# Row-sum strips and the fifth key block's strips at the second unit of a head pair

## What was changed

The values product is split into ranges of key blocks, and the row sums have their own function. In pairs 4 to 15 of each layer, the fifth block's strips are issued one unit later, between the odd unit's scores and its turn. The row-sum strips of every pair are issued behind the odd unit's turn. VectorE's `take_att` of a pair is issued one unit later, behind the odd unit's maximum and inverse, with one more wait for its own last product. No arithmetic changes.

```diff
--- before.py
+++ after.py
@@ -863,16 +863,20 @@
                         i = pe.transpose(out, prob[u % 2][:, c * P:(c + 1) * P], ident)
                     i.then_inc(pt_p.sem, 1)
 
-                def values(v):
-
-                    tt = v // 4
-                    w(pe, pt_a, l, 2 * v + 2)
-                    if v >= 2:
-                        w(pe, at_v, l, v - 1)
-                    if 2 * v in MOD_TURNS:
-                        pe.wait_ge(mod_ev, MODT * l + 4 + 4 * MOD_TURNS[2 * v])
-                    nk = 5 if tt < NS else 1
-                    for c in range(nk):
+                def chunks_of(v):
+
+                    return 5 if v // 4 < NS else 1
+
+                def values(v, c0, c1):
+
+                    tt, nk = v // 4, chunks_of(v)
+                    if c0 == 0:
+                        w(pe, pt_a, l, 2 * v + 2)
+                        if v >= 2:
+                            w(pe, at_v, l, v - 1)
+                        if 2 * v in MOD_TURNS:
+                            pe.wait_ge(mod_ev, MODT * l + 4 + 4 * MOD_TURNS[2 * v])
+                    for c in range(c0, c1):
                         for a in range(2):
                             if tt == PROMPT:
                                 val = vv[:, PROMPT, DH * a:DH * a + DH]
@@ -882,7 +886,11 @@
                                 val = v_cache[:, DH * a:DH * a + DH]
                             i = mm(ps[a * DH:(a + 1) * DH, 6 + v % 2, 0:P], val, turned(2 * v + a)[:, c * P:(c + 1) * P],
                                    c, nk)
-                    i.then_inc(pv_p.sem, 1)
+                    if c1 == nk:
+                        i.then_inc(pv_p.sem, 1)
+
+                def spread_sums(v):
+
                     w(pe, rc_v, l, v + 1)
                     for a in range(2):
                         sums = recip[:, 2 * v + a:2 * v + a + 1].broadcast_to([P, DH])
@@ -905,16 +913,23 @@
                 for u in range(NU):
                     if u + 2 < NU:
                         score(u + 2)
+                    v = u // 2 - 1
+                    late = HQ // 2 <= v < NS * HQ // 2
+                    if late and u % 2 == 1:
+                        values(v, 4, chunks_of(v))
                     turn_probs(u)
-                    if u >= 2 and u % 2 == 0:
-                        values(u // 2 - 1)
+                    if v >= 0 and u % 2 == 0:
+                        values(v, 0, 4 if late else chunks_of(v))
+                    if v >= 0 and u % 2 == 1:
+                        spread_sums(v)
                     if u == NS * HQ + 1:
                         w(pe, hr_g, l, hr_g.per)
                         gate_ret(0)
                     if u in MOD_TURNS:
                         w(pe, at_v, l, u // 2 - 1)
                         mod_group(l, MOD_TURNS[u], 6 + (u // 2) % 2)
-                values(NU // 2 - 1)
+                values(NU // 2 - 1, 0, chunks_of(NU // 2 - 1))
+                spread_sums(NU // 2 - 1)
 
                 w(pe, pv_p, l, NU)
                 def state_product(n):
@@ -1849,6 +1864,8 @@
                     w(V, pv_p, l, 2 * v + 2)
                     if v % 4 == 0:
                         w(V, hr_g, l, 2 * (v // 4) + 2)
+                    if v >= 1:
+                        w(V, at_v, l, v)
                     step.do(V.tensor_copy(recip_t, ps[:, 6 + v % 2, P:2 * P]))
                     TT(out=attT[:, v % 4, tok(v // 4)], in0=ps[:, 6 + v % 2, 0:P], in1=recip_t, op=ALU.mult
                        ).then_inc(at_v.sem, 1)
@@ -1858,8 +1875,8 @@
                     row_max(u)
                     if u >= 3 and u % 2 == 1:
                         invert_sums((u - 3) // 2)
-                    if u >= 4 and u % 2 == 0:
-                        take_att((u - 4) // 2)
+                    if u >= 5 and u % 2 == 1:
+                        take_att((u - 5) // 2)
                 take_att(NU // 2 - 2)
                 invert_sums(NU // 2 - 1)
                 take_att(NU // 2 - 1)
```

## What the kernel has to compute

```python
def one_block(qi):
    s = jnp.einsum('bqhgd,bkhd->bhgqk', qi, k, preferred_element_type=jnp.float32) * scale
    p = jax.nn.softmax(s, axis=-1).astype(v.dtype)
    return jnp.einsum('bhgqk,bkhd->bqhgd', p, v)

o = lax.map(one_block, qb)
```

## Baseline

| | before |
|---|---|
| median of three runs | 2254.87 us (2249.12 to 2256.53) |
| the profiled execution's time | 2252.73 us |
| its span | 2250.9 us |
| TensorE matmul busy | 2044.6 us (91%) |
| TensorE weight load busy | 1657.8 us (74%) |
| VectorE busy | 1340.7 us (60%) |
| ScalarE busy | 836.6 us (37%) |
| TensorE's share of the chain that ended last | 85% |

### Profiler output for the unedited kernel

One profiled execution on the slowest core, in us unless ns is written; L12 is line 12 of the kernel. 1 busy time (PEld: TensorE's weight loads), 2 busy tenths in 40 slices (PEclk: granted clock), 3 DMA queues, 4 the chain that ended last, 5 costly groups with the idle time before them and its releaser, 6 DMA issues.

```text
span 2250.9 us, 27337 instructions
## 1 busy us (share of the span) xinstructions
PE 2044.6 (91%) x11199; PEld 1657.8 (74%) x11199; DVE 1340.7 (60%) x1791; ACT 836.6 (37%) x1050; POOL 262.0 (12%) x210
## 2 busy tenths in 40 slices
PE   4999899999999869999789999999999994999991
PEld 2687555699998658888547765648999984888881
DVE  2486345444454568888668843553354454888893
ACT  2225521200011247888432454121001212778771
POOL 2142010200000210000112401010000000001002
PEclk8999999999999869999889999999999995999996
DMA  9224710312314479999632244021312324899984
GB/s 348 81 113 171 268 42 1 113 38 75 128 42 168 171 298 406 410 412 403 261 136 79 104 199 151 10 75 38 113 38 94 124 85 159 334 412 408 417 331 159
DMA packets 95151, 417.17 MB, mean 185 GB/s; under 512 B 7545, under 2 KB 9641, under 8 KB 64177
## 3 DMA queue, kind: packets, MB, share of 16 engines
q1 hardware_dynamic: 71376, 331.89, 38.2%
q0 software_dynamic: 18864, 65.62, 7.8%
q10 hardware_dynamic: 4784, 17.87, 2.0%
HBM read 378.85 MB, written 36.50 MB: 185 GB/s over the span
## 4 chain that ended last, share of the span: by engine, by line
PE 85%; DVE 8%; ACT 3%; DMA 2%; issue 2%; POOL 0%; SPq 0%; DVEq 0%; POOLq 0%; ACTq 0%
PE ps L718 75%; PE ps L863 2%; PE ps L730 2%; PE ps L1176 1%; DMA work<-in_x_sample_dram 1%; ACT work L1441 1%; PE ps L1187 1%; DVE work L1781 1%; DVE k_low L1801 1%; DVE q_stacked L1796 1%; PE ps L928 1%; DVE work L1787 0%; DMA ring_lo<-y_dram,slots_u 0%; PE ps L773 0%; PE ps L1093 0%
## 5 line engine op out<-in xcount | busy, mean ns | idle before, releaser
L2177 DVE TENSOR_TENSOR expert_low<-ring_lo,expert_high 128x2048 fp32r<-128x2048 f32 x172 | 386.3, 2286 | 3.6 <-ACT expert_high L1576 3.6
L1576 ACT ACTIVATE expert_high<-ring_lo 128x2048 fp32r<-128x2048 f32 x172 | 326.3, 1914 | 108.9 <-PE ps L718 92.9
L718 PE MATMUL ps<-ring_lo,hT 128*128 128x512 f32 (+1 forms) x800 | 323.0, 560 | 14.0 <-ACT work L1487 5.4
L718 PEld LDWEIGHTS ps<-ring_lo,hT 128*128 128x128 f32 x800 | 151.4, 193 | 162.1 <-issue 157.2
L718 PE MATMUL ps<-expert_high,x_high 128*128 128x512 f32 x512 | 207.8, 406 | 9.2 <-DVE expert_low L2177 9.2
L718 PE MATMUL ps<-expert_high,x_low 128*128 128x512 f32 x512 | 202.6, 396 | 0.0
L718 PE MATMUL ps<-expert_low,x_high 128*128 128x512 f32 x512 | 201.2, 393 | 0.0
L1514 ACT ACTIVATE work<-ps 128x640 f32<-128x640 f32 x48 | 33.9, 706 | 441.6 <-PE ps L718 441.6
L718 PE MATMUL ps<-h_hi,w_hi 128*128 128x320 f32 x768 | 175.1, 309 | 2.7 <-POOL h_lo L2335 2.7
L718 PE MATMUL ps<-h_hi,slot_rounded 128*128 128x320 f32 x768 | 175.1, 309 | 0.0
L718 PE MATMUL ps<-h_lo,w_hi 128*128 128x320 f32 x768 | 174.9, 309 | 0.0
(11 more groups left out here) (303 smaller groups left out, 3700.3 us busy)
## 6 DMA issues: line engine op xcount, KB each, us to landing
ring_lo<-in_w_up_dram SPq DMA_DIRECT2D x64, 1024.0 KB, 8.0
ring_lo<-in_w_gate_dram SPq DMA_DIRECT2D x54, 1024.0 KB, 7.9
ring_lo<-in_w_down_dram SPq DMA_DIRECT2D x54, 1024.0 KB, 8.2
ring_lo<-in_w_in_dram SPq DMA_DIRECT2D x26, 2048.0 KB, 8.0
ring_lo<-in_w_mod_dram SPq DMA_DIRECT2D x24, 2048.0 KB, 12.5
y_dram<-branch ACTq DMA_DIRECT2D x32, 512.0 KB, 8.2
work<-in_w_down_dram SPq DMA_DIRECT2D x10, 1024.0 KB, 8.2
work<-in_w_gate_dram SPq DMA_DIRECT2D x10, 1024.0 KB, 8.2
```

Source lines behind the costliest of these rows:

```text
L718: return pe.matmul(out, lhsT, rhs, start=(k == 0), stop=(k == n - 1))
L1576: A(e_high[n % HIGH], e_raw[n % RAW], ACT.Copy).then_inc(ec_a.sem, 1)
L2177: TT(out=e_low[n % RAW], in0=e_raw[n % RAW], in1=e_high[n % HIGH].bitcast(F32), op=ALU.subtract).then_inc(el_v.sem, 1)
```

## Measured

The edit hardly moved the run time (+0.22%).

The changed kernel takes 2258.54 us (median of nine runs, 2255.07 to 2262.25) against 2253.72 us for the kernel before (nine runs, 2249.12 to 2257.35). The ratio is 1.0022 with a 95% interval of 1.0012 to 1.0032: slower, by 4.8 us between the medians (2.7 to 7.2 us by the interval).

A forecast was written before the change was run, and what follows sets the result against it. TensorE was taken to bound the attention sweep, with ScalarE setting 1.60 us of each 4.42 us pair. Savings of 0.15 us in 32 pairs, 4.8 us, led to 2250 us, with a range of 2244 to 2255.5 us.

The forecast's parts named there:

- The row sums in the wait behind the odd turn: Row-sum strips moved behind the odd turn: 0.32 us leaves TensorE's own stretch, 0.30 us idle there; pair saves likely 0.15 us.
- the switch: On TensorE in the attention sweep, a change between kinds of work was said to show 0.17 us of idle weight load.
- The split of the fifth block: Fifth block's strips moved behind the odd unit's scores: stays within part two, removes nothing, adds one switch of 0.17 us.
- VectorE's take, one unit later: VectorE's take in the sweep moves to when its inputs have just come and no engine waits soon; counted as nothing.
- The slower ending: Each pair pays two or three more 0.17 us switches and sums no longer fit: 0.2 us more, 2261 us; slower 0.06.

## Looking back

### Why the prediction was wrong

I had predicted 2250 us, with a range of 2244 to 2255.5 us; the changed kernel took 2258.54 us, 4.8 us more than before. The main cause is the split of the values product. The fifth block's strips alone, of 64 stationary columns, between scores and turn, of 128 columns, make two more changes of the stationary operand's width in each of pairs 4 to 15. TensorE's weight load stood idle for 0.19 us ahead of the strips and for 0.17 us behind them. A late pair (one of pairs 4 to 15 without a modulation group, from ScalarE's take of one even unit to that of the next) became 0.29 us longer: 4.28 against 4.57 us with the row sums behind the odd turn, 4.42 against 4.71 us with them ahead of it. With the split undone and all else of the change kept, the kernel took 2249.1 us, 0.21% less than before (0.11% to 0.32%).

- **The row sums in the wait behind the odd turn.** I had said that they take 0.32 us, or 0.22 us without the switch, out of TensorE's own stretch, that they fit into 0.30 us of its idle time, and that a pair saves likely 0.15 us and the kernel 4.8 us. Without the split the mechanism held in the late pairs: the even-to-odd stretch lost 0.22 us (2.79 to 2.57 us by ScalarE's takes), since a gap still stands behind the strips, the odd-to-even stretch grew by 0.08 us (1.62 to 1.70 us), and a pair fell from 4.42 to 4.28 us. For the whole the agreement is partly luck: the sum took the saving in all 32 pairs, but in pairs 0 to 3 of each layer the time grew by 0.07 us each. Sweeps and their endings were 2.1 us shorter in the traces, where the medians differ by 3.6 us and the ratio of 0.9979 stands for 4.7 us.
- **The split of the fifth block.** This is the step that failed. I had said that the move "removes nothing" and "adds a switch between kinds of work" of 0.17 us, and then left the likely saving of 0.15 us as if that price were already paid. A small group between two others has a switch on either side, two and not one, in a stretch in which TensorE never waits. Its price of 0.29 us is twice the saving. Over a layer the row sums' move took the sweep from 101.1 to 99.5 us, and the split took it from there to 101.9 us. Only in the two pairs of a layer with a modulation group, where TensorE had waited 1.46 us for ScalarE, did the split cost nothing; these became 0.22 us shorter by it (13.30 to 13.08 us).
- **What a switch is.** I had read the idle 0.17 us as the cost of going from one kind of work to another. The rows of before already showed more: it stands where `128*64` meets `128*128`, and not between scores and turns, which are different work of one width. Two unused products put ahead of the odd turn in the kernel before had gaps of 0.19 and 0.17 us around them with 64 columns, and none with 128.
- **VectorE's take, one unit later.** I had counted nothing, since no engine would wait for it soon. Inside the sweep that held: the trace after names VectorE's inverse as releaser of the row sums, with 0.17 us, but row sums of 128 columns started while that inverse, the next pair's by the code, was still running; so it was the width there too. At the end of the sweep it failed. The row sums of the last pair but one now come behind the last turn, VectorE takes that pair before it makes the last inverse, and the last row sums wait 0.59 us for that inverse. The retention starts 1.63 us after ScalarE's last take instead of 1.05 us: 0.58 us a layer, 1.2 us in all. With the late strips and VectorE's later take kept, but the row sums ahead of the odd turn, it was 1.05 us again.
- **The slower ending.** I named it: two or three more switches a pair and row sums that no longer fit, 0.2 us more, 2261 us. Its kind is what happened: a late pair had four more changes of width and took 0.15 us more, though the row sums did fit but for 0.08 us. The 0.06 that I gave to slower stood beside 0.67 for within 0.3%; the 2261 us of this ending and the measured 2258.54 us (0.22% slower) both lie within 0.3%, and yet my range ended at 2255.5 us, below either. So the range left out an ending that I had named.
- **The rest of the time.** Sweeps (1.7 us) and endings (1.2 us) account for 2.8 us of 4.8 us (interval 2.7 to 7.2 us), which the interval allows as the whole. Beyond that, single traces differ by stretches at a lower granted clock, at places that differ from run to run, in instructions that did not change. One in the retention cost 1.65 us in one trace of the changed kernel and was missing in another; it stood in four of five traces with the changed order or a part of it, and in none of four without. Whether the changed order makes such stretches more frequent was not settled.

The Trainium skill bears on this, "TensorEngine Tiling (Array Packing)", section Key Properties: changing the tiling mode, not only the tile, drains TensorE. The trace agrees, with idle weight loads of 0.17 to 0.19 us at each change between 128x64 and 128x128, and with no gap between the two 64-column tiles of one group.

### What to carry to other kernels

When small products are to fill a wait of TensorE, look at the size of their stationary operand in the rows: a group whose width differs from its neighbours' costs a gap on either side, so it pays only where both gaps and the passes fit into time that was idle. Keep products of one width together, and don't split such a group to even out the work. Look at the end of a loop by itself: an order of work that is hidden inside it can be waited for behind its last step, as the last row sums waited for VectorE here. And test the parts of a change alone: here the kernel was 0.21% faster with one part and 0.22% slower with both.

### What the runs showed of the hardware

- A change between stationary operands of 64 and 128 columns left TensorE's weight load idle for 0.17 to 0.19 us, in either direction, at every such change in the late pairs shown. All products of 64 columns also wrote one half of the output partitions; which of the two makes the gap was not tested.
- Four passes with 64 stationary columns took about 0.22 us where the two products of a pair stand in the two halves of the columns; four with 128 columns took 0.44 to 0.45 us. Row sums of 128 columns, though free of gaps, gained only 0.07 us a pair; the stretch was then back at the 1.62 us that ScalarE sets.
- VectorE's reciprocal took 0.15 us on 128x2 elements and 0.94 us on 128x128.
- Two traces of the changed kernel with equal sweeps differed by 3.5 us in span. One retention stretch accounts for 1.65 us of it, at a granted clock of 0.83 from 320 to 330 us in one trace and 1.00 in the other.
